# Gate rows, decay matrices and scores of a gated matrix-memory branch moved ahead of its heads

### Which function is being tuned?

```python
qk = jax.nn.silu(causal_dwconv(jnp.concatenate([aq, ak], axis=-1), mlstm_conv_w[l], mlstm_conv_b[l]))
mq, mk = jnp.split(qk, 2, axis=-1)
hcell = mlstm_chunkwise(mq.reshape(b, s, H_A_2, DH_A_2) * DH_A_2 ** -0.5, mk.reshape(b, s, H_A_2, DH_A_2),
                        av.reshape(b, s, H_A_2, DH_A_2), ai, jax.nn.log_sigmoid(af))
...
y_a = jax.nn.sigmoid(ao) * hn * jax.nn.silu(az)

u = causal_dwconv(ba * jax.nn.sigmoid(bb), conf_dw_w[l], conf_dw_b[l])
y_b = jax.nn.silu(layernorm(u, conf_ln_g[l], conf_ln_b[l])) * jax.nn.silu(bz)
```

### Which lines change?

The tile of the gates is streamed and multiplied before the query tiles. The gate rows are made on VectorE between the low parts of the query tiles. Behind the query tiles TensorE turns the rows to columns and spreads the row `g` of all four heads, each once instead of twice, over two banks; the causal mask is subtracted and the exponentials are taken beside the key tiles, in four buffers instead of two. After the value tiles TensorE makes the scores of all four heads, each in a bank of its own, and then transposes and products, the transposes one head ahead. VectorE weighs all heads first and then divides. Of the steps of the 31-tap convolution, 24 move beside the gate tiles of the conformer; the query tiles have 32 (before 40), the heads 24 (before 81); what is left after the second gate and the merge runs beside and behind the conformer's projection `bz`.

```diff
...
@@ -211,11 +211,12 @@
         else:
             tiles(v)
 
-    for n in ("ba", "bb", "aq", "ak"):
+    for n in ("ba", "bb"):
         part(n)
     at = AT_2["ai"][0]
     tiles(np.concatenate([pad(w[:, at:at + 4], 32), pad(w[:, at + 4:at + 8], 96)], 1))
-    part("av")
+    for n in ("aq", "ak", "av"):
+        part(n)
...
-    def dve(self, V, conv=None):
+    def dve(self, V, conv=None, first=0):
         for j in range(KT):
-            if conv:
+            if conv and j >= first:
                 conv.dve(V, 4)
             self.c.split_through(V, self.proj.g + j + AHEAD)
...
-        self.gate.dve(V)
+        self.gate.dve(V, self.conv, 2)
...
@@ -2373,34 +2374,34 @@
...
+        self.wt = [c.room("w", [P, NT, S]) for _ in range(4)]
...
-        self.p_aq, self.p_ak = Proj(c, KT, c.ht, ready), Proj(c, KT, c.ht, ready)
+        self.p_if = Proj(c, 1, c.ht, ready)
+        self.p_aq = Proj(c, KT, c.ht, ready)
+        self.decay, self.exp = c.span("ml_decay", 4), c.span("exp_made", 8)
+        self.rows_turned, self.cols_made, self.g_spread = c.span("turned", 1), c.span("gate_cols", 2), c.span("gate_spread", 1)
+        self.before_rows = c.hand_over({4: self.decay.at(1), 5: self.decay.at(3), 6: self.cols_made.end()})
+        self.p_ak = Proj(c, KT, c.ht, ready)
         self.convs = [Conv(c, "qk_conv_done", pad, dst, self.TAPS, lambda i, j, h=h: col(c, "convw", 16 * i + 8 * h + j), made=p.out.at)
...
-        self.rows_turned, self.cols_made = c.span("turned", 1), c.span("gate_cols", 2)
-        self.before_rows = c.hand_over({0: self.cols_made.end()})
...
-        self.wt = [c.room("w", [P, NT, S]) for _ in range(2)]
...
-        self.scored, self.decay, self.exp = c.span("scored", 4), c.span("ml_decay", 4), c.span("exp_made", 8)
+        self.scored = c.span("scored", 4)
...
-        after = {}
+        after = {h: self.weighted.at(2 * h + 1) for h in range(4)}
         for h in (2, 3):
-            b = h % 2
-            after.update({b: self.decay.at(h), 2 + b: self.weighted.at(2 * h + 1), 4 + b: self.copied.at(h),
-                          6 + b: self.out.at(h)})
+            after.update({4 + h % 2: self.copied.at(h), 6 + h % 2: self.out.at(h)})
         self.before = c.hand_over(after)
...
@@ -2417,32 +2418,30 @@
...
+        self.p_if.pe(T)
         self.p_aq.pe(T)
-        self.p_ak.pe(T)
-        self.p_if.pe(T)
-        self.w_av.pe(T)
...
         T.wait_ge(*self.rows_made.end())
-        T.wait_ge(*self.before_rows[0])
+        T.wait_ge(*self.l_sel.end())
+        for b in (4, 5, 6):
+            if self.before_rows[b]:
+                T.wait_ge(*self.before_rows[b])
         for w, src in enumerate((G, nm)):
             for k in range(NT):
-                ins = T.transpose(c.ps[0][:, (w * 2 + k) * 4:(w * 2 + k) * 4 + 4], src[:, k * P:(k + 1) * P],
+                ins = T.transpose(c.ps[6][:, (w * 2 + k) * 4:(w * 2 + k) * 4 + 4], src[:, k * P:(k + 1) * P],
                                   c.ident[0:4, 0:4])
         ins.then_inc(self.rows_turned.sem, 1)
-        T.wait_ge(*self.l_sel.end())
-        T.wait_ge(*self.silu.end())
+        for h in range(4):
+            ins = T.matmul(c.ps[4 + h // 2][:, h % 2 * S:(h % 2 + 1) * S], self.sel[0:4, h * P:(h + 1) * P], g,
+                           start=True, stop=True)
+        ins.then_inc(self.g_spread.sem, 1)
+        self.p_ak.pe(T)
+        self.w_av.pe(T)
 
         def scores(h):
-            b = h % 2
-            gb, sp = c.ps[b], c.ps[2 + b]
-            if h >= 2:
-                T.wait_ge(*self.decay.at(h - 2))
-                T.wait_ge(*self.weighted.at(2 * (h - 2) + 1))
-            else:
-                T.wait_ge(*self.before[b])
-                T.wait_ge(*self.before[2 + b])
-            for k in range(NT):
-                T.matmul(gb[:, k * S:(k + 1) * S], self.sel[0:4, h * P:(h + 1) * P], g, start=True, stop=True)
+            sp = c.ps[h]
+            T.wait_ge(*self.before[h])
+            T.wait_ge(*self.silu.at(KT + 2 * h + 1))
             for k in range(NT):
                 for kk in range(2):
                     ins = T.matmul(sp[:, k * S:(k + 1) * S], self.mq[:, 2 * h + kk, k * P:(k + 1) * P],
@@ -2459,7 +2458,7 @@
             for kk in range(NT):
                 for k in range(NT):
                     ins = T.transpose(c.ps[4 + b][:, kk * S + k * P:kk * S + (k + 1) * P],
-                                      self.wt[b][:, k, kk * P:(kk + 1) * P], c.ident[:, :])
+                                      self.wt[h][:, k, kk * P:(kk + 1) * P], c.ident[:, :])
             ins.then_inc(self.turned.sem, 1)
 
         def values(h):
@@ -2475,12 +2474,12 @@
                                    self.v[:, kk, h * S:(h + 1) * S], start=kk == 0, stop=kk == 1)
             ins.then_inc(self.valued.sem, 1)
 
-        scores(0)
-        scores(1)
         for h in range(4):
-            turn(h)
-            if h + 2 < 4:
-                scores(h + 2)
+            scores(h)
+        turn(0)
+        for h in range(4):
+            if h + 1 < 4:
+                turn(h + 1)
             values(h)
         for j in range(4):
             self.g_ao.proj.pe(T, j)
@@ -2499,53 +2498,54 @@
 
     def act(self, A):
         c, a, lead = self.c, self.c.a, self.LEAD
-        func_of(self.p_aq, A, ACT.Identity, col(c, "bin_aq", 0, 8), lambda j: self.pads[0][:, j, lead:lead + S])
+        lf, F, g, G, ones, nm = (self.rows[0:4, i, :] for i in range(6))
+        for j, ps in self.p_if.on_act(A):
+            A.activation(self.gi[:, :], ps, ACT.Identity, bias=col(c, "bin_if")).then_inc(self.p_if.out.sem, 1)
+        A.wait_ge(*self.p_if.out.end())
+        A.activation(lf, self.gi[32:36, :], ACT.Copy).then_inc(*a.tick())
+        A.wait_ge(*a.last())
+        A.activation(F, lf, ACT.Abs).then_inc(*a.tick())
+        bias = col(c, "bin_aq", 0, 8)
+        for j, ps in self.p_aq.on_act(A):
+            A.activation(self.pads[0][:, j, lead:lead + S], ps, ACT.Identity,
+                         bias=bias[:, j:j + 1]).then_inc(self.p_aq.out.sem, 1)
+            if j == 0:
+                A.wait_ge(*a.last())
+                A.activation(F, F, ACT.Exp, scale=-1.0).then_inc(*a.tick())
+            if j == 1:
+                A.wait_ge(*a.last())
+                A.activation(F, F, ACT.Ln, bias=1.0).then_inc(self.forget.sem, 1)
         bias = col(c, "bin_ak", 0, 8)
         for j, ps in self.p_ak.on_act(A):
             A.activation(self.pads[1][:, j, lead:lead + S], ps, ACT.Identity,
                          bias=bias[:, j:j + 1]).then_inc(self.p_ak.out.sem, 1)
-            if j in (2, 4, 6):
-                self.act_silu(A, 0, j // 2 - 1)
-        for j, ps in self.p_if.on_act(A):
-            A.activation(self.gi[:, :], ps, ACT.Identity, bias=col(c, "bin_if")).then_inc(self.p_if.out.sem, 1)
-        c.round_through(A, self.w_av.g + 3)
+            if j == 0:
+                A.wait_ge(*self.rows_turned.end())
+                A.activation(self.cl[:, 0, :, :], c.ps[6][:, 0:8].rearrange("p (t h) -> p t h", t=NT),
+                             ACT.Copy).then_inc(self.cols_made.sem, 1)
+                A.activation(self.cl[:, 1, :, :], c.ps[6][:, 8:16].rearrange("p (t h) -> p t h", t=NT),
+                             ACT.Exp).then_inc(self.cols_made.sem, 1)
+                A.wait_ge(*self.cols_made.end())
+            if j in (3, 4):
+                for h in (2 * (j - 3), 2 * (j - 3) + 1):
+                    A.wait_ge(*self.decay.at(h))
+                    for k in range(NT):
+                        wt = self.wt[h][:, k, :]
+                        A.activation(wt, wt, ACT.Exp, bias=self.cl[:, 0, k, h:h + 1]).then_inc(self.exp.sem, 1)
+            if j in (5, 6, 7):
+                self.act_silu(A, 0, j - 5)
+        c.round_through(A, self.w_av.g + 1)
         self.act_silu(A, 0, 3)
-        lf, F, g, G, ones, nm = (self.rows[0:4, i, :] for i in range(6))
-        A.wait_ge(*self.p_if.out.end())
-        A.activation(lf, self.gi[32:36, :], ACT.Copy).then_inc(*a.tick())
-        A.wait_ge(*a.last())
-        A.activation(F, lf, ACT.Abs).then_inc(*a.tick())
-        A.wait_ge(*a.last())
-        A.activation(F, F, ACT.Exp, scale=-1.0).then_inc(*a.tick())
-        A.wait_ge(*a.last())
-        A.activation(F, F, ACT.Ln, bias=1.0).then_inc(self.forget.sem, 1)
         for i in range(KT):
             c.round_through(A, self.w_av.g + i + AHEAD)
             if i % 2:
                 self.act_silu(A, 1, i // 2)
-        A.wait_ge(*self.rows_turned.end())
-        A.activation(self.cl[:, 0, :, :], c.ps[0][:, 0:8].rearrange("p (t h) -> p t h", t=NT),
-                     ACT.Copy).then_inc(self.cols_made.sem, 1)
-        A.activation(self.cl[:, 1, :, :], c.ps[0][:, 8:16].rearrange("p (t h) -> p t h", t=NT),
-                     ACT.Exp).then_inc(self.cols_made.sem, 1)
-        A.wait_ge(*self.cols_made.end())
-
-        def exponent(h):
-            A.wait_ge(*self.decay.at(h))
-            for k in range(NT):
```

(81 more changed lines are left out.)

### What does the profiler show before the change?

The page is one execution under the profiler, slowest core; times in us unless marked ns, Lnnn a source line. Parts: engine busy times, 40 slices in busy tenths (PEclk is TensorE's granted clock), DMA queues, the critical chain, the costliest instruction groups (busy, mean ns, idle before and its releaser), DMA issues.

```text
span 3485.5 us, 60919 instructions
## 1 busy us (share of the span) xinstructions
PE 3266.7 (94%) x19496; PEld 2863.2 (82%) x19496; DVE 2351.7 (67%) x4879; ACT 1884.2 (54%) x3470; POOL 301.1 (9%) x390
## 2 busy tenths in 40 slices
PE   7899999999979899899999979999889999879999
PEld 6779987998869879889888867888679888768887
DVE  3656655665899524674888897666655888896665
ACT  3554445444525435555666685555555666785554
POOL 0200020000000000000333300000001333200000
PEclk9999999999989999999999999999999999999999
DMA  5245543555515463435555504555425555406554
GB/s 200 79 139 181 186 173 97 193 185 177 167 57 176 153 216 105 141 131 180 187 186 184 184 5 154 193 193 192 150 92 181 187 185 184 136 6 205 193 193 150
DMA packets 149254, 547.12 MB, mean 157 GB/s; under 512 B 16650, under 2 KB 16698, under 8 KB 148608
## 3 DMA queue, kind: packets, MB, share of 16 engines
q1 hardware_dynamic: 143136, 521.21, 44.4%
q0 software_dynamic: 5984, 24.08, 2.0%
HBM read 542.01 MB, written 3.20 MB: 156 GB/s over the span
## 4 chain that ended last, share of the span: by engine, by line
PE 61%; issue 19%; DVE 12%; POOL 4%; ACT 4%; POOLq 0%; DVEq 0%; DMA 0%; ACTq 0%
PE bank L543 17%; PE bank L545 17%; PE bank L544 17%; POOL parts L3827 4%; PE bank L1255 2%; DVE second_hot L4093 2%; DVE ring_low L475 1%; DVE first_hot L4088 1%; DVE acc L2284 1%; PE bank L2212 1%; PE bank L2854 1%; PE bank L1403 1%; PE bank L625 1%; DVE H L4100 1%; ACT ring_high L469 1%
## 5 line engine op out<-in xcount | busy, mean ns | idle before, releaser
L475 DVE TENSOR_TENSOR ring_low<-ring,ring_high 128x1024 fp32r<-128x1024 f32 x943 | 1144.4, 1222 | 507.6 <-ACT ring_high L469 503.9
L469 ACT ACTIVATE ring_high<-ring 128x1024 fp32r<-128x1024 f32 x943 | 981.0, 1051 | 100.3 <-PE bank L545 96.6
L3862 PE MATMUL bank<-h_feat,ring_high 128*128 128x512 f32 x2048 | 723.9, 399 | 0.0
L543 PE MATMUL bank<-h_feat,ring_high 128*128 128x256 f32 x1984 | 573.1, 289 | 20.8 <-DVE ring_low L475 16.1
L3863 PE MATMUL bank<-h_feat,ring_low 128*128 128x256 f32 x2048 | 575.2, 281 | 0.0
L544 PE MATMUL bank<-h_feat,ring_low 128*128 128x256 f32 x1984 | 566.9, 286 | 0.0
L545 PE MATMUL bank<-h_feat,ring_high 128*128 128x256 f32 x1984 | 566.8, 286 | 0.0
L543 PE MATMUL bank<-ring_low,hid_high 128*128 128x512 f32 x1280 | 499.3, 390 | 6.0 <-DVE hid_low L4124 4.4
L545 PE MATMUL bank<-ring_high,hid_high 128*128 128x512 f32 x1280 | 499.2, 390 | 0.0
L544 PE MATMUL bank<-ring_high,hid_low 128*128 128x512 f32 x1280 | 499.0, 390 | 0.0
L3862 PEld LDWEIGHTS bank<-h_feat,ring_high 128*128 128x128 f32 x2048 | 384.8, 188 | 96.2
(11 more groups left out here) (554 smaller groups left out, 4239.9 us busy)
## 6 DMA issues: line engine op xcount, KB each, us to landing
ring<-stream SPq DMA_DIRECT2D x994, 512.0 KB, 3.3
row<-rows POOLq DMA_DIRECT2D x15, 512.0 KB, 5.7
bias_c<-bias_by_distance POOLq DMA_DIRECT2D x1, 3072.0 KB, 18.9
x_kept<-x_tok POOLq DMA_DIRECT2D x2, 1024.0 KB, 6.4
x_tok<-x_kept POOLq DMA_DIRECT2D x2, 1024.0 KB, 6.1
bias_a<-bias_by_distance POOLq DMA_DIRECT2D x1, 1536.0 KB, 13.8
x_tok<-x POOLq DMA_DIRECT2D x1, 1024.0 KB, 5.6
mem<-mem POOLq DMA_DIRECT2D x1, 1024.0 KB, 9.7
```

The lines of the kernel that those rows point to most:

```text
L469: A.activation(self.high[:, g % HIGH, :], self.ring[:, g % RING, :], ACT.Copy).then_inc(self.rounded, 1)
L475: V.tensor_tensor(self.low[:, g % RING, :], self.ring[:, g % RING, :], self.high[:, g % HIGH, :].bitcast(F32), ALU.subtract).then_inc(self ...
L543: T.matmul(out, lh, rl, start=start, stop=False, **kw)
L3862: T.matmul(out[:, :], wh[:, at], c.ht_both[:, :, n, :], start=n == 0, stop=False, skip_group_check=True)
```

### How fast was the old version?

| | |
|---|---|
| time, median of 3 runs | 3481.97 us (3470.32 to 3485.89) |
| profiled execution | 3487.6 us, span 3485.5 us |
| busy in the span | TensorE 3266.7 us (94%), VectorE 2351.7 us (67%), ScalarE 1884.2 us (54%) |
| low part of a tile, L475, VectorE | 1222 ns, mean of 943 |
| subtraction of the causal mask, L2592, VectorE | 686 to 691 ns, four in all |
| transposes of the weighted scores, L2461, TensorE | 3.3 us busy, 16 in all |
| spreading of the gate row, L2445, TensorE | 6.4 us busy, 16 in all |

### What happened to the run time?

The kernel now needs 0.7% less time.

The changed kernel takes 3451.93 us (median of 5 runs, 3449.89 to 3464.47) beside 3478.96 us (5 runs) of the kernel before on the same chip: ratio 0.993, 95% interval 0.9905 to 0.9955. On a second chip it took 3458.72 us beside 3487.3 us: ratio 0.9922, interval 0.9908 to 0.9935. The gain is 24 to 29 us.

The account below looks back on a forecast made before the run. TensorE was taken to set the pace until the value tiles end, VectorE's chain in the heads. Heads 21.7 plus gate rows 4 minus moved steps 3 gave 23 us gain, so 3459 us, range 3445 to 3473.

Parts of the forecast that it names:

- The heads: Four heads after the value tiles: 26 us forecast instead of 47.7, a gain of 21.7 us.
- TensorE with 25.3 us: In the heads after the change: scores 11.6, products 10.4 and transposes 3.3 us, less where the clock is full.
- VectorE at 21: In the heads after the change: about 21 us, 1.9 value sums, 9.5 for 24 steps, the rest weighing and scaling.
- the steps of the other convolution stood in the heads' way: In the heads: convolution steps of 0.396 us stand between heads; taking 57 of 81 out removes 22.6 us.
- Gate rows beside the query tiles: Up to the value tiles' end: most of 8.0 us idle TensorE back, less about 4 for spreading and turning; 4 gained.
- The moved steps: Behind the conformer's projection: the last eight steps, 3.2 us, come after the last split and show for about 2 us.
- the rest of the move: Convolution steps moved beside the gate tiles and projection, other than the last eight: may cost 1 us.
- The strongest way to the other side: Heads at half clock, 34 us; moved steps, 15.8 us in projection, half bare: 8 us gain, 3474 us; within 0.5% 0.24.

### Why was the prediction right?

The kernel went from 3478.96 to 3451.93 us. The main cause is the stretch in which the four heads run with no weight tiles beside them, and which shrank from 47.7 to 19.6 us in the traces: 57 of 81 convolution steps left it, and the new order keeps VectorE from waiting once they are gone. 3459 us was forecast, with a range of 3445 to 3473; the gain forecast was 23 us and came out at 27.0 by the medians, 24 by the ratio. That it came so close is partly luck: up to the end of the block the traces gain 28.3 us, 5 more than forecast, and behind the block the traced execution loses 5.6 that the forecast did not have. Point by point:

- The heads were forecast at 26 us; they take 19.6 (gain 28.1 instead of 21.7). This is the term that was mis-sized. The forecast charged TensorE with 25.3 us, the times that scores, products and transposes had in the kernel before at a mean granted clock of 0.79, and let it set the length. At the granted clock of 1.00 they take 7.1, 7.8 and 2.2 us, 17.1 in all, and VectorE sets the length: it is busy 19.0 of 19.6 us, and the chain of waits runs over it. (TensorE is busy 18.9 us of the stretch, because the next weight tiles' products begin 3.2 us before its end.) The forecast had put VectorE at 21; its own terms, 43.6 us busy less 22.6 for steps and 2.8 for subtractions, give 18.2.
- That the steps of the other convolution stood in the heads' way, at 0.396 us each, was right. With the forward moves kept and the 57 steps put back among the heads, the heads took 41.9 us, 22.3 more, and the gain in the total fell from some 27 to 4 us.
- The steps alone would not have done it. With only the steps moved the heads took 36.3 us and the kernel gained 11 us; with only the forward moves they took 41.9. Apart the two bring 11.4 and 5.8 us of the heads, together 28.1. As long as VectorE is full (43.6 of 47.7 us) the waits hide behind it; when it is emptied, they come to light, 9.8 us for scores and 4.4 for products. The forecast weighed the work of the two engines and gave the waits between them no price; it does not say that the 22.6 us of steps can be had only with the new order.
- The part of the forward moves that counts is the order in the heads: all scores first, transposes one head ahead, all weighing before all dividing. With that alone undone the heads took 32.1 us, 12.6 more, with VectorE's work nearly unchanged (19.4 us); 3.4 of the 12.6 us are the last two heads' products, which ran at a lower granted clock (0.75 over the second half). The 4 us between 36.3 and 32.1 us are left for the gate rows, gate columns and decay matrices made early. That is a difference of two runs; no run undid these alone.
- Gate rows beside the query tiles were to give 4 us: most of 8.0 us of idle TensorE, less 4 for spreading and turning rows. The stage up to the end of the value tiles shrank by 2.0 us, from 127.0 to 125.0, and by 2.3 with the convolution steps put back, so the steps moved into it cost 0.3. This term was too large by some 2 us. Spreading took only 2.0 us of TensorE, but the idle time went from 7.0 to 2.4 us and not to nothing: TensorE now waits for low parts beside the query and key tiles. There the exponential and the logarithm of the gates load their tables, 1.28 us each, between the rounding of the query tiles, and the chain of waits passes through both:

```profile
887.68 1.28 ACT L2514
...
889.39 0.70 ACT ring_high L470
...
890.71 1.28 ACT L2517
...
892.43 0.96 ACT ring_high L470
893.41 1.23 DVE ring_low L476
```

  These loads are not a new cost. The chain of the kernel before passes through the same two, ahead of the value tiles:

```profile
934.37 1.28 ACT L2519
...
936.10 1.28 ACT L2521
```

  The Trainium skill (ScalarE: Activation LUTs, What ACT_TABLE_LOAD costs) gives about 1283 ns for a load. This trace agrees, with 1.28 us. The Trainium skill adds there a drain of some 1380 ns to every switch. Here the load starts 0.02 us after the activation ahead of it has ended (887.66, 887.68) and the next activation starts 0.02 us after the load (888.98), so that the switch takes 1.3 us in all, and the measurement decides.
- The moved steps were to show for about 2 us behind the conformer's projection, and the rest of the move for 1. With 56 steps left out of the computation the stretch from the first merge's split to the conformer's mean took 73.65 us instead of 74.77, and the second merge behind it 47.92 us at a granted clock of 0.97 instead of 48.98 at 0.94: 2.2 us, half of it by waiting and half by the clock, and 0.3 ahead of the heads. The forecast was right in size and named only the wait for the last steps. VectorE was idle 11.4 of 20 us in that projection and took the steps in.
- The strongest way to the other side, half clock in the heads and half of the steps bare, did not come. The clock in the heads before, in three stretches of 5 us (TensorE busy, granted clock, DMA share, GB/s), shows where half clock stood:

```profile
963.00:968.00 5.00, 4.48 (x18) 1.00 0.19 78
968.00:973.00 5.00, 2.03 (x12) 1.00 0.00 0
973.00:978.00 5.00, 5.00 (x13) 0.51 0.00 0
```

  After a stretch in which TensorE was busy 2.03 of 5 us the clock was 0.51, near the lower level of 1.2 GHz. In the changed kernel it was 1.00, the upper level of 2.4 GHz, over heads in which TensorE is busy 18.9 of 19.6 us. The Trainium skill (TensorE: Matmul & The Clock Gate, What's actually happening) says that the gate follows how busy the engine has lately been. By that a dense order of scores and products keeps the upper level, and these traces agree.

What stays open is a few microseconds behind the block. In the profiled execution of the kernel before, the rest of the program took 2273 us, in those of the changed kernel and of all variants 2279 to 2284. TensorE makes the same 12078 recorded products there and is busy 2156 us before and 2162 to 2167 us in the others, so it is TensorE that ran slower for the same work. Why it does, and whether the faster executions without a trace do too, is not known: only one execution of the kernel before has a trace, and no experiment aimed at it.

### What carries over to other kernels?

Where one engine is full and others wait on it, its surplus work and the waits of the others have to go together: taking out either alone brings the smaller part, here 11 and 6 of 28 us. Filler work belongs where a stream keeps another engine busy and this one is idle (22 us of it cost 2.2 there), and not between the links of a chain. In such a chain, do each kind of step for all heads before the next kind, as far as banks and buffers reach.

### What was not expected of the hardware?

The same 32 records of scores took 11.6 us of TensorE at granted clocks between 0.51 and 1.00, and 7.1 us at 1.00. So a time read from rows of an interrupted stretch is not the time of that work once the stretch is dense. A shorter trace did not always mean an equally shorter program: with the steps put back the block ended 10.9 us earlier in the trace and the total gained 3.9. Behind the block the same 12078 products kept TensorE busy 2162.9 us there and 2155.8 in the kernel before. And filler steps can cost twice: the 56 steps behind the first merge held TensorE up for 1.1 us, and with them the second merge, the same work, ran 1.1 us longer, at a granted clock of 0.94 instead of 0.97, in two pairs of traces.
